# The four sums of each group's down operands on GpSimd, behind its activation products, in place of on VectorE

## The chip, the cores and the metric

One core of a Trainium2 chip runs one program. The time is device microseconds (us) for the whole program; engines are named as in the profile: PE is TensorE (matmuls), PEld its weight loads, DVE VectorE, ACT ScalarE, POOL GpSimd, SP SyncE (here the queue that issues most DMAs).

## What is computed

A two-layer trunk: a gated DeltaNet layer, then a stick-breaking attention layer, 1024 tokens with 16 learned tokens ahead of them (1040), model width 1024. Each layer ends with a feed-forward network, and that is all the change touches:

```
def swiglu(h, w_gate_up, w_down):
    gu = h @ w_gate_up
    return (jax.nn.silu(gu[..., :D_FF]) * gu[..., D_FF:]) @ w_down
```

`D_FF` is 2816. `h` here is already RMS-normalised. All is float32.

## The kernel before

**Seven products in place of eight.** Both feed-forward networks (the kernel calls each a mill; `mill(m)` exists once for every engine) use Strassen-Winograd: operand and weight are cut in 2x2 blocks, and seven block products with some sums give the 2x2 output. A float32 product is itself three fp32r products of high and low halves: ACT rounds to the high half (`RH` for weights, L1452), DVE subtracts it from the whole to get the low half (`RL`, L2023), and a step on PE needs both.

**Pairs, groups and steps.** The gate/up half has 22 pairs `p` (GP = 22): an even pair is 256 columns of gate, written to the buffer `sg`, the odd pair behind it the same columns of up, written to `ua`. Two pairs are a group `g` (11 in each layer). Each pair is seven products or steps, numbered through the network by `STEPS`; each step is 24 matmuls of 260 columns in the first network and 12 of 512 in the second. Pairs 0 and 1 are interleaved (steps 0 to 13); pair 2 begins at step 14. The down half is 12 more pairs from p = 22 on, in three chunks; its first pairs, 22 and 23, are interleaved again, from step 154, which is called N in what follows.

**What follows a step.** PE leaves the product in PSUM. ACT copies the first product of a pair to block (1,0) (`first_sum`, L1459); DVE adds every other product into the blocks (`evict`, L2057). PE may reuse a PSUM place when that is done: in the first network step n needs the eviction of step n-4 (for the first product of a pair: its copy by ACT), in the second of step n-8. Weights are held in rings of 4 and 5 slots, so that ACT and DVE work 3 or 4 steps ahead of PE. A finished gate block is scaled by DVE (L2065), goes through Silu on ACT (L1464) and is scaled again on POOL (L1085); a finished up block is multiplied by it on POOL (`activated`, L1092). These are the activation products. POOL also makes the sums of weight blocks (`weight_sum`, L1079).

**Operands of the down half.** The 2x2 blocks of the product in `ua` are Winograd operands of the down half, with four sums of them: `down_operands(g)`. Before, DVE runs it, in the next pair (L2072, L2073, L2075, L2078): two differences from `ua` to blocks (1,1) and (0,0) of `sg`, whose old content is used up, then two sums in place in `ua`. SP stores all seven in DRAM (`keep_first`, `keep_rest`): L788 the two in `sg`, when two sums are done, and L790 the last two, when all four are. The down half loads them back (`QF`), ACT rounds them (`refill_high`, L1470) and DVE makes the low halves (`refill_low`, L2084).

**What orders the work.** Every engine has its own list of instructions in a fixed order, written out by loops over the step number n; semaphores hold an instruction until what it needs is done, and with it everything behind it on its engine. `f_a` counts activation products, `f_x` the sums of down operands, `st_a` to `st_d` the stores, `f_d` evictions. Stores follow their sums at once: SP has nothing ahead of them. `out_free` says what must be over before a block of a new pair is first written. DVE calls `down_operands(g)` in iteration n = 15, 29 and so on: behind the low half for some steps ahead, before the low half and the eviction of the next iteration. POOL's loop calls weight sums, then activation products due at n.

Of the kernel before, what the change touches and what calls it, by code (L numbers as in the profile page):

```python
# [7 lines left out]
ALU = mybir.AluOpType  # L8
# [107 lines left out]
GP = 2 * FG  # L116
# [80 lines left out]
def trunk(nc, x, meta_tokens, gdn_norm_g, gdn_w_in, gdn_conv_w, gdn_a_log, gdn_dt_bias, gdn_onorm_g,  # L197
# [22 lines left out]
    with ctx:  # L220
# [367 lines left out]
        def since(ended, n):  # L588

            return ended[0], ended[1] + n  # L590
# [11 lines left out]
        def out_free(m, p, b):  # L602

            n = BLOCKS.index(b)
            if p < 2:
                return [(ss_r, R0[P_O] + 2)] if m.layer and p == 0 and b[1] else []
            if p <= GP + 1:
                g = p // 2
                if p % 2 == 0:
                    return [since(m.f_a, 4 * (g - 1) + n + 1) if n in (1, 3) else since(m.st_c, 16 * g)]  # L610
                return [since({0: m.st_a, 1: m.st_d, 2: m.st_b, 3: m.st_d}[n], 16 * g)]
            return [since(m.f_h, INTO_NO[p - 2, n] + 1)]

        def step_done(p, i):
# [278 lines left out]
        def _(pool):  # L893
# [22 lines left out]
            n = 3  # L916
            for v in range(LEVELS):
                b = 1 << v
# [141 lines left out]
            def mill(m):  # L1060
# [26 lines left out]
                def activated(p, n):  # L1087
# [3 lines left out]
                    pool.wait_ge(*since(m.f_r, 4 * g + n + 1))  # L1091
                    pool.tensor_tensor(m.out_block(p, b), m.out_block(p, b), m.out_block(p - 1, b), ALU.mult).then_inc(m.f_a[0], 1)  # L1092

                def into_stream(p, n):

                    b = BLOCKS[n]
                    c, j = divmod(p - GP, 4)
                    pool.wait_ge(*since(m.f_d, COMPLETE[p, b]))
                    if c:
                        pool.wait_ge(*since(m.f_h, INTO_NO[p - 4, n] + 1))  # L1100
                    dst = m.half_stream(2 * j + b[0], b[1])
                    pool.tensor_tensor(dst, dst, m.out_block(p, b), ALU.add).then_inc(m.f_h[0], 1)  # L1102
# [17 lines left out]
                for n in range(4, len(STEPS) + 4):  # L1120
                    for p, i in SUM_AT.get(n, []):
                        weight_sum(p, i)
                    for p, b in FINISH_AT.get(n, []):
                        if p >= GP:
                            into_stream(p, b)
                        elif p % 2:
                            activated(p, b)
                        else:
                            gate_scaled(p, b)

# [535 lines left out]
        def _(dve):  # L1666
# [347 lines left out]
            def mill(m):  # L2014
# [49 lines left out]
                        dve.wait_ge(r_r, R0[ph] + b[1] + 1)  # L2064
                    dve.tensor_tensor(m.out_block(p, b), m.out_block(p, b), m.factor(b[1]), ALU.mult).then_inc(m.f_s[0], 1)  # L2065

                def down_operands(g):

                    p = 2 * g + 1
                    b11, b12, b21, b22 = (m.out_block(p, b) for b in ((0, 0), (0, 1), (1, 0), (1, 1)))  # L2070
                    dve.wait_ge(*since(m.f_a, 4 * g + 4))
                    dve.tensor_tensor(m.out_block(p - 1, (1, 1)), b12, b22, ALU.subtract).then_inc(m.f_x[0], 1)  # L2072
                    dve.tensor_tensor(m.out_block(p - 1, (0, 0)), b12, b11, ALU.subtract).then_inc(m.f_x[0], 1)  # L2073
                    dve.wait_ge(*since(m.f_x, 4 * g + 2))
                    dve.tensor_tensor(b12, b22, m.out_block(p - 1, (0, 0)), ALU.subtract).then_inc(m.f_x[0], 1)  # L2075
                    dve.wait_ge(*since(m.f_x, 4 * g + 3))
                    dve.wait_ge(*since(m.st_a, 16 * (g + 1)))
                    dve.tensor_tensor(b21, b21, b12, ALU.subtract).then_inc(m.f_x[0], 1)  # L2078

                def refill_low(c, i):  # L2080

                    kn = DOWN_K[c][1]
# [34 lines left out]
                for n in range(1, len(STEPS) + 1):  # L2117
                    for w in ahead(n, m.ring):
                        block_low(w)
                    if n == 2:  # L2120
                        dve.wait_ge(*since(m.q_t, 4))
                        for k in range(4):
                            gained_less(5, k, 4 + k, 0, 4)
                        dve.wait_ge(*since(m.q_p, 5))
                        dve.wait_ge(*since(m.q_t, 8))
                        whole_low(4, m.q_b, 4)
                    evict(n - 1)
                    for p in range(0, GP, 2):
                        for b in range(4):
                            if GATE_STEP[p, BLOCKS[b]] == n - 1:  # L2130
                                scaled(p, b)
                    p, i = STEPS[n - 1]
                    if i == 0 and p % 2 == 0 and 2 <= p <= GP:
                        down_operands(p // 2 - 1)
                    if n == 6:
                        whole_low(2, m.q_c, 5)
                    if n == 8:
                        whole_low(5, m.q_c, 6)
                    if n == 9:
                        whole_low(3, m.q_c, 7)  # L2140
                    if n in REFILL_AT:
                        refill_low(*REFILL_AT[n])
                    if m.layer == 0 and n in Y_AT:
                        for t in Y_AT[n]:
                            stream_low(t)
                    if m.layer == 0 and n == len(STEPS) - 1:
                        gain(6, KVN, 16 * (P_KV.slot0[0] + 1))
# [764 lines left out]
```

## Time and profile before

| | |
|---|---|
| median of 3 runs | 2903.98 us (2898.47 to 2909.09) |
| profiled execution | 2907.49 us, of which the span of the instructions is 2905.7 us |
| granted TensorE clock over the span | 0.984 of full speed |
| busy in the span | PE 96%, PEld 87%, DVE 68%, POOL 43%, ACT 38% |
| first network, all steps | about 836 to 1490 us of the span |
| second network, all steps | about 2215 to 2885 us |
| moved by DMA | 289.82 MB, mean 100 GB/s |

An engine's busy share is over the whole span, and stretches of it have different limits. Idle time of an engine counts only where another one ends up waiting for it.

### The profile page before, as it was taken

Reading aid. Unit: us, or ns where it says so; the run is one execution under the profiler, and the core shown is the slowest. Engines: PE = TensorE matmul, PEld = TensorE weight load, DVE = VectorE, ACT = ScalarE, POOL = GpSimd, SP = SyncE. Lnnn points to the kernel's source line nnn. Section 1 sums busy time; section 2 is a strip of 40 time slices with the busy share of each in tenths; the row PEclk is TensorE's granted clock in tenths of the full one; section 3 lists DMA queues with packets and bytes.
Section 4 is the critical chain, followed back from the end, with each engine's and each line's share of the span. In section 5 each row is a group of like instructions: output and inputs, shape, how many; then the busy total and the mean of one; then the engine's idle time right before and its main releaser. Section 6 shows DMA issues by size and latency. Waiting matters only on the chain. (4 is left out here: it accounts for less than half of the span.)

```text
span 2905.7 us, 48520 instructions
## 1 busy us (share of the span) xinstructions
PE 2789.6 (96%) x19378; PEld 2527.1 (87%) x19378; DVE 1972.0 (68%) x2514; ACT 1100.9 (38%) x1968; POOL 1254.1 (43%) x1072
## 2 busy tenths in 40 slices
PE   8999989999989999999998999899999999999998
PEld 7999978888989999999998998788887788887776
DVE  6767536777456777777777444477747888888776
ACT  4211235555443323333434201466734333334333
POOL 2000135665254556555663100233333766664664
PEclk9999989999999999999999999999999999999999
DMA  4333411221202332234431425554310233234432
GB/s 127 90 95 95 119 54 60 73 71 48 70 19 72 109 110 81 99 134 149 147 122 44 147 98 171 144 119 108 82 59 29 95 109 105 87 106 174 155 127 87
DMA packets 214235, 289.82 MB, mean 100 GB/s; under 512 B 9435, under 2 KB 150892, under 8 KB 214012
## 3 DMA queue, kind: packets, MB, share of 16 engines
q1 hardware_dynamic: 203434, 248.42, 27.5%
q0 software_dynamic: 10368, 38.21, 3.9%
q8 instruction: 156, 2.56, 0.4%
q14 instruction: 67, 0.55, 0.1%
q10 hardware_dynamic: 210, 0.07, 0.0%
HBM read 203.56 MB, written 83.12 MB: 99 GB/s over the span
## 5 line engine op out<-in xcount | busy, mean ns | idle before, releaser
L2023 DVE TENSOR_TENSOR RL<-RAW,RH 128x512 fp32r<-128x512 f32 (+1 forms) x408 | 398.0, 976 | 255.1 <-ACT RH L1452 253.4
L1452 ACT ACTIVATE RH<-RAW 128x512 fp32r<-128x512 f32 (+1 forms) x408 | 247.8, 617 | 712.9 <-POOL RAW L1079 271.1
L2680 PE MATMUL PS<-QP,RH 128*128 128x512 f32 x1584 | 497.1, 395 | 0.0
L2683 PE MATMUL PS<-QP,RH 128*128 128x260 f32 x1584 | 417.2, 284 | 0.0
L2682 PE MATMUL PS<-QP,RH 128*128 128x260 f32 x1584 | 416.9, 284 | 0.0
L2680 PEld LDWEIGHTS PS<-QP,RH 128*128 128x128 f32 x1584 | 300.6, 190 | 67.8
L2680 PE MATMUL PS<-QP,RL 128*128 128x512 f32 x792 | 314.7, 397 | 19.0 <-DVE QP L2084 11.7
L2682 PEld LDWEIGHTS PS<-QP,RH 128*128 128x128 f32 x1584 | 302.2, 191 | 0.0
L2683 PEld LDWEIGHTS PS<-QP,RH 128*128 128x128 f32 x1584 | 301.5, 190 | 0.0
L1079 POOL TENSOR_TENSOR RAW<-RAW 128x512 f32<-128x512 f32 (+1 forms) x136 | 206.2, 1517 | 157.0 <-DVE RL L2023 151.7
L2682 PE MATMUL PS<-QP,RL 128*128 128x260 f32 x792 | 226.8, 286 | 26.4 <-DVE RL L2023 11.8
L2276 PE MATMUL PS<-YH,WL 128*128 128x346 f32 (+1 forms) x768 | 247.6, 322 | 3.6 <-DVE WL L1670 3.6
L2278 PE MATMUL PS<-YH,WH 128*128 128x346 f32 (+1 forms) x768 | 246.9, 321 | 0.0
L2277 PE MATMUL PS<-YL,WH 128*128 128x346 f32 (+1 forms) x768 | 246.5, 321 | 0.0
L2683 PE MATMUL PS<-QP,RL 128*128 128x260 f32 x792 | 225.5, 285 | 0.0
L2680 PEld LDWEIGHTS PS<-QP,RL 128*128 128x128 f32 x792 | 150.0, 189 | 59.0 <-issue 17.8
L2682 PEld LDWEIGHTS PS<-QP,RL 128*128 128x128 f32 x792 | 151.3, 191 | 29.4 <-DVE RL L2023 21.0
L953 POOL DMA_DIRECT2D s_in<-obuf x32 | 30.8, 961 | 335.6 <-ACT obuf L1238 335.6
L1079 POOL TENSOR_TENSOR RAW<-TS,RAW 128x512 f32<-128x512 f32 (+1 forms) x68 | 89.0, 1308 | 176.5 <-DVE RL L2023 176.1
L2057 DVE TENSOR_TENSOR sg<-PS,sg 128x520 f32<-128x520 f32 (+1 forms) x240 | 161.5, 685 | 2.9 <-DMA s_a<-sg 2.9
L2057 DVE TENSOR_TENSOR ua<-PS,ua 128x520 f32<-128x520 f32 (+1 forms) x240 | 160.9, 683 | 2.2 <-PE PS L2680 2.1
L1079 POOL TENSOR_TENSOR TS<-RAW 128x512 f32<-128x512 f32 (+1 forms) x68 | 114.2, 1680 | 97.2 <-DMA RAW<-in_ffn_w_gate_up 56.6
(361 smaller groups left out, 7102.8 us busy)
## 6 DMA issues: line engine op xcount, KB each, us to landing
RAW<-in_ffn_w_gate_up SPq DMA_DIRECT2D x44, 1024.0 KB, 5.1
s_in<-obuf POOLq DMA_DIRECT2D x32, 520.0 KB, 4.4
raw<-in_gdn_w_in SPq DMA_DIRECT2D x32, 512.0 KB, 4.1
RAW<-in_ffn_w_down SPq DMA_DIRECT2D x16, 1024.0 KB, 5.4
QF<-s_a SPq DMA_DIRECT2D x12, 1040.0 KB, 8.6
QF<-s_a SPq DMA_DIRECT2D x12, 1024.0 KB, 8.2
s_a<-ua SPq DMA_DIRECT2D x22, 520.0 KB, 2.8
s_a<-ua SPq DMA_DIRECT2D x22, 512.0 KB, 3.2
```

The source lines that it names most:

```text
L953: pool.dma_start(s_in_w[h + s * 8:h + s * 8 + 1].rearrange("t p c j -> p (t c) j"), obuf[:, j % 2, :].rearrange("p (c j) -> p c j", j=C)). ...
L1079: pool.tensor_tensor(out, a, b, op).then_inc(m.f_sum[0], 1)
L1452: act.activation(m.RH[n % m.ring][:, 0:kn, :], m.weight_block(p, i), ACT.Copy).then_inc(m.f_hi[0], 1)
L2023: dve.tensor_tensor(m.RL[n % m.ring][:, 0:kn, :], m.weight_block(p, i), m.RH[n % m.ring][:, 0:kn, :].bitcast(F32), ALU.subtract).then_inc( ...
L2057: dve.tensor_tensor(m.parts(m.out_block(p, w)), z, m.parts(m.out_block(p, r)), ALU.add).then_inc(m.f_d[0], 1)
L2276: pe.matmul(PS[:, bank, 0:n], wl, xh, start=(k == 0), stop=False)
L2277: pe.matmul(PS[:, bank, 0:n], wh, xl, start=False, stop=False)
L2278: m = pe.matmul(PS[:, bank, 0:n], wh, xh, start=False, stop=(k == KT - 1))
L2680: done = pe.matmul(acc, w, x, start=first, stop=last)
L2682: pe.matmul(acc[:, 0, :], w, x[:, 0, :], start=first, stop=last)
L2683: done = pe.matmul(acc[:, 1, :], w, x[:, 1, :], start=first, stop=last)
```

## The change

`down_operands` moves unaltered from DVE's list to POOL's, where it follows the fourth activation product of its group. The first write to a block of the next pairs, which before could rely on DVE's own order behind the sums, gets waits of its own in `out_free`: blocks (0,0) and (1,1) of an even pair wait for three sums, all blocks of an odd pair for four.

```
@@ out_free
             if p <= GP + 1:
                 g = p // 2
                 if p % 2 == 0:
-                    return [since(m.f_a, 4 * (g - 1) + n + 1) if n in (1, 3) else since(m.st_c, 16 * g)]
-                return [since({0: m.st_a, 1: m.st_d, 2: m.st_b, 3: m.st_d}[n], 16 * g)]
+                    return [since(m.f_a, 4 * (g - 1) + n + 1)] if n in (1, 3) else [since(m.st_c, 16 * g), since(m.f_x, 4 * (g - 1) + 3)]
+                return [since({0: m.st_a, 1: m.st_d, 2: m.st_b, 3: m.st_d}[n], 16 * g), since(m.f_x, 4 * (g - 1) + 4)]
@@ gpsimd: mill
+                def down_operands(g):
+
+                    p = 2 * g + 1
+                    b11, b12, b21, b22 = (m.out_block(p, b) for b in ((0, 0), (0, 1), (1, 0), (1, 1)))
+                    pool.wait_ge(*since(m.f_a, 4 * g + 4))
+                    pool.tensor_tensor(m.out_block(p - 1, (1, 1)), b12, b22, ALU.subtract).then_inc(m.f_x[0], 1)
+                    pool.tensor_tensor(m.out_block(p - 1, (0, 0)), b12, b11, ALU.subtract).then_inc(m.f_x[0], 1)
+                    pool.wait_ge(*since(m.f_x, 4 * g + 2))
+                    pool.tensor_tensor(b12, b22, m.out_block(p - 1, (0, 0)), ALU.subtract).then_inc(m.f_x[0], 1)
+                    pool.wait_ge(*since(m.f_x, 4 * g + 3))
+                    pool.wait_ge(*since(m.st_a, 16 * (g + 1)))
+                    pool.tensor_tensor(b21, b21, b12, ALU.subtract).then_inc(m.f_x[0], 1)
...
                             activated(p, b)
+                            if b == 3:
+                                down_operands(p // 2)
@@ vector: mill (down_operands as above, with dve)
...
-                    p, i = STEPS[n - 1]
-                    if i == 0 and p % 2 == 0 and 2 <= p <= GP:
-                        down_operands(p // 2 - 1)
```

It moves 88 instructions (11 groups, 2 networks, 4 each). The lists of PE, ACT and SP stay as they were.

DVE, where pair 2 of the first network begins; `RL` is a low half of weights, `ua` and `sg` with `PS` are evictions. Before:

```order
712 L2023 TENSOR_TENSOR RL_0<-RAW_0,RH_0 128x512
713 L2072 TENSOR_TENSOR sg<-ua 128x520
714 L2073 TENSOR_TENSOR sg<-ua 128x520
715 L2075 TENSOR_TENSOR ua<-ua,sg 128x520
716 L2078 TENSOR_TENSOR ua<-ua 128x520
717 L2023 TENSOR_TENSOR RL_0<-TS_0,RH_0 128x512
718 L2057 TENSOR_TENSOR sg<-PS,sg 128x520
```

After (the lines of DVE's code have other numbers, L2038 for L2023 and L2072 for L2057):

```order
711 L2072 TENSOR_TENSOR ua<-PS,ua 128x520 x2
712 L2038 TENSOR_TENSOR RL_0<-RAW_0,RH_0 128x512
713 L2038 TENSOR_TENSOR RL_0<-TS_0,RH_0 128x512
714 L2072 TENSOR_TENSOR sg<-PS,sg 128x520
715 L2038 TENSOR_TENSOR RL_0<-RAW_0,RH_0 128x512
716 L2072 TENSOR_TENSOR sg<-PS,sg 128x520
```

The low half of step 19 (from `TS`) and the eviction of step 15 stand right behind the low half of step 18.

POOL at the same place; L1085 scales a gate block, L1092 is an activation product, L1079 a weight sum. Before:

```order
298 L1085 TENSOR_TENSOR sg<-sg,rs_both 128x520 x2
299 L1092 TENSOR_TENSOR ua<-ua,sg 128x520 x2
300 L1079 TENSOR_TENSOR RAW_0<-TS_0,RAW_0 128x4x128
301 L1079 TENSOR_TENSOR RAW_0<-RAW_0 128x4x128
302 L1085 TENSOR_TENSOR sg<-sg,rs_both 128x520 x2
```

After:

```order
299 L1092 TENSOR_TENSOR ua<-ua,sg 128x520 x2
300 L1099 TENSOR_TENSOR sg<-ua 128x520
301 L1100 TENSOR_TENSOR sg<-ua 128x520
302 L1102 TENSOR_TENSOR ua<-ua,sg 128x520
303 L1105 TENSOR_TENSOR ua<-ua 128x520
304 L1079 TENSOR_TENSOR RAW_0<-TS_0,RAW_0 128x4x128
305 L1079 TENSOR_TENSOR RAW_0<-RAW_0 128x4x128
```

The weight sums of pair 3 stand behind the four moved sums.

DVE where the down half begins (N + 1 and on), first network; L2084 makes the low half of a loaded down operand. Before:

```order
1054 L2023 TENSOR_TENSOR RL_0<-RAW_0,RH_0 128x512
1055 L2072 TENSOR_TENSOR sg<-ua 128x520
1056 L2073 TENSOR_TENSOR sg<-ua 128x520
1057 L2075 TENSOR_TENSOR ua<-ua,sg 128x520
1058 L2078 TENSOR_TENSOR ua<-ua 128x520
1059 L2084 TENSOR_TENSOR QP_0<-QF_0,QP_0 128x4x520
1060 L2023 TENSOR_TENSOR RL_0<-RAW_0,RH_0 128x512
1061 L2084 TENSOR_TENSOR QP_0<-QF_0,QP_0 128x4x520
```

After:

```order
1014 L2038 TENSOR_TENSOR RL_0<-RAW_0,RH_0 128x512
1015 L2086 TENSOR_TENSOR QP_0<-QF_0,QP_0 128x4x520
1016 L2038 TENSOR_TENSOR RL_0<-RAW_0,RH_0 128x512
1017 L2086 TENSOR_TENSOR QP_0<-QF_0,QP_0 128x4x520
1018 L2038 TENSOR_TENSOR RL_0<-RAW_0,RH_0 128x512
```

The low half of the operand for step N+4 (the first L2084, now L2086) no longer stands behind the sums.

## Rows read from the trace of the kernel before

**Rows 1.** The page: busy time, share of the span and instructions of each engine
```profile
PE 2789.6 (96%) x19378; PEld 2527.1 (87%) x19378; DVE 1972.0 (68%) x2514; ACT 1100.9 (38%) x1968; POOL 1254.1 (43%) x1072
```
**Rows 2.** Busy time by stretch: from:to, length, each engine's busy us, granted clock, DMA
```profile
917.00:930.00 13.00, 7.00 (x40) 6.82 (x40) 8.91 (x14) 1.90 (x3) 3.69 (x3) 0.74 0.53 184
930.00:1300.00 370.00, 370.00 (x3091) 370.00 (x3090) 277.59 (x333) 113.77 (x187) 221.77 (x149) 1.00 0.29 99
1327.00:1337.00 10.00, 6.88 (x46) 6.71 (x44) 7.43 (x7) 5.74 (x7) 1.28 (x1) 0.83 0.28 107
...
1360.00:1370.00 10.00, 8.25 (x69) 8.07 (x68) 6.01 (x9) 3.31 (x6) 8.76 (x7) 1.00 0.00 0
...
2274.00:2283.00 9.00, 6.34 (x22) 4.79 (x21) 8.71 (x14) 2.23 (x4) 1.77 (x2) 0.81 0.70 236
2290.00:2640.00 350.00, 350.00 (x1520) 284.93 (x1519) 293.93 (x331) 111.14 (x183) 219.74 (x147) 1.00 0.32 108
2665.00:2674.00 9.00, 4.63 (x14) 3.67 (x14) 6.46 (x6) 4.01 (x5) 0.13 (x1) 0.81 0.31 117
```
**Rows 3.** The waits, whole span: who waited for whom, us in total, times, longest
```profile
DVE sg L2072 <- POOL ua L1092: 17.3, 5, 7.6
```
**Rows 4.** Timeline, first network, first group: start, us, engine, line, [idle before <-releaser]
```profile
916.89 2.53 POOL L1092 TENSOR_TENSOR ua<-ua,sg 128x520 f32<-128x520 f32 x2
...
919.45 0.70 DVE L2072 TENSOR_TENSOR sg<-ua 128x520 f32<-128x520 f32 x1 [7.58 <-POOL ua L1092]
...
922.75 0.69 DVE L2057 TENSOR_TENSOR sg<-PS,sg 128x520 f32<-128x520 f32 x1
...
923.59 0.56 PE L2682 MATMUL PS<-QH,RL 128*128 128x260 f32 x1 [6.00 <-DVE sg L2057]
```
**Rows 5.** Timeline, second network, first group
```profile
2271.24 2.54 POOL L1092 TENSOR_TENSOR ua<-ua,sg 128x512 f32<-128x512 f32 x2
...
2276.47 0.68 DVE L2023 TENSOR_TENSOR RL<-RAW,RH 128x512 fp32r<-128x512 f32 x1
...
2278.50 1.27 POOL L1079 TENSOR_TENSOR RAW<-TS,RAW 128x512 f32<-128x512 f32 x1 [4.72 <-DVE RL L2023]
```
**Rows 6.** Timeline, first network, last group and start of the down half
```profile
1312.44 2.73 DVE L2084 TENSOR_TENSOR QP<-QF,QP 128x2080 fp32r<-128x2080 f32 x1
...
1312.94 3.39 POOL L1092 TENSOR_TENSOR ua<-ua,sg 128x520 f32<-128x520 f32 x1
...
1322.62 0.68 DVE L2023 TENSOR_TENSOR RL<-RAW,RH 128x512 fp32r<-128x512 f32 x1
...
1322.78 1.68 POOL L1092 TENSOR_TENSOR ua<-ua,sg 128x520 f32<-128x520 f32 x1 [3.47 <-DVE ua L2057]
...
1327.65 0.70 DVE L2078 TENSOR_TENSOR ua<-ua 128x520 f32<-128x520 f32 x1
...
1331.26 0.60 ACT L1459 ACTIVATE ua<-PS 128x520 f32<-128x520 f32 x1 [9.20 <-DMA s_a<-ua]
```
**Rows 7.** Timeline, second network, last group
```profile
2660.52 1.67 POOL L1092 TENSOR_TENSOR ua<-ua,sg 128x512 f32<-128x512 f32 x1 [3.43 <-DVE ua L2057]
...
2669.99 0.60 ACT L1459 ACTIVATE ua<-PS 128x512 f32<-128x512 f32 x1 [9.96 <-DMA s_a<-ua]
...
2672.41 2.29 DVE L2084 TENSOR_TENSOR QP<-QF,QP 128x2048 fp32r<-128x2048 f32 x1 [2.47 <-ACT QP L1470]
```
**Rows 8.** One line's instructions: duration in ns, min/median/max, first and last start
```profile
L2072 DVE TENSOR_TENSOR sg<-ua x22: 693/1776/1780, 919.5 to 2662.2; 128x520 f32<-128x520 f32 x11, 128x512 f32<-128x512 f32 x11
...
L1092 POOL TENSOR_TENSOR ua<-ua,sg x88: 1285/1306/3390, 906.0 to 2660.5; 128x520 f32<-128x520 f32 x44, 128x512 f32<-128x512 f32 x44
```
**Rows 9.** Timeline of POOL, second network, one group inside
```profile
2428.19 1.30 POOL L1079 TENSOR_TENSOR RAW<-TS,RAW 128x512 f32<-128x512 f32 x1 [3.95 <-DVE RL L2023]
2432.57 1.30 POOL L1079 TENSOR_TENSOR RAW<-RAW 128x512 f32<-128x512 f32 x1 [3.08 <-DVE RL L2023]
```
**Rows 10.** The 22 stores that L788 issues: us from issue to landing
```profile
DMA to landing us min/median/max: 2.8/2.8/4.6
```

More of the change, by code:

```diff
@@ L2065, in scaled @@
                     dve.tensor_tensor(m.out_block(p, b), m.out_block(p, b), m.factor(b[1]), ALU.mult).then_inc(m.f_s[0], 1)
[L2067 to L2078, printed above, removed]
                 def refill_low(c, i):
```

## The prediction, made before the changed kernel ran

> **What bounds the kernel now.** The page's first part says that PE is busy 96% of the span [rows 1]. So work taken from DVE (68%) is worth nothing by itself; only time in which PE stands still, or runs at the lower clock, can be won. Where that is, the busy times by stretch tell [rows 2]. In the inside of both gate/up halves PE is busy 370.00 of 370 us and 350.00 of 350 us. Those stretches hold the moved work of 9 and 9 of the 11 groups, and nothing is to be won there. What is left are the four places where a half begins or ends its groups: in 917 to 930 PE is idle 6.0 us, in 1327 to 1337 3.1 us, in 2274 to 2283 2.7 us, in 2665 to 2674 4.4 us. In each the granted clock also falls from 2.4 to 1.2 GHz for a while, behind the idle time: a mean of 0.74 over 13 us is 0.26 x 13 / 0.5 = 6.8 us at the low level, which costs half of that, 3.4 us; the other three cost 1.7 us each. The four places lose 16.2 us idle and 8.5 us by the clock, 24.7 us together: the most that can be won.
>
> The list of waits names one cause [rows 3]: DVE's first sum waited 17.3 us, in five groups, for POOL's activation products. The timelines of the four places show what it does, and a second wait, ACT's for the last store.
>
> At the first group DVE sits 7.58 us in front of L2072 until POOL's fourth product ends at 919.42, then does four sums, alone 0.7 us each, then the low half and the eviction of step 15 at 922.75 that PE waits for; PE resumes at 923.59 [rows 4]. In the second network PE waits for the low half of step 20, which DVE makes at 2276.47, also behind the sums [rows 5].
>
> At the last group DVE has the sums, the fourth from 1327.65 to 1328.35, ahead of the L2084 that PE needs for step N+4. ACT waits 9.20 us with L1459 for the store of the fourth sum; behind it stand the rounding of the operand for N+6 and then DVE's next L2084 [rows 6]. The second network is alike: 9.96 us, and that L2084 at 2672.41 [rows 7].
>
> **The change part by part.** What leaves DVE: 88 instructions. Alone one takes 0.70 us [rows 4], beside POOL's work 1.78 us (the median of L2072), so a group costs DVE up to 2 x 1.78 + 2 x 0.70 = 5.0 us. What comes to POOL: 88 instructions of the same shape as L1092, whose median is 1.3 us [rows 8], so 5.2 us a group and, with some of them held up, up to 4 x 1.7 = 6.8 us.
>
> *Inside the halves: 0.* The cover is POOL's idle time. Behind the fourth product it waits 3.95 and 3.08 us for DVE before two weight sums, 7.0 us in all [rows 9], and 5.2 to 6.8 us fit in. The weight sum behind is then at most some 3 us late; the step it feeds is the ninth from the start of the even pair, and PE, at 2.77 us a step (350 us / 1520 matmuls x 12 [rows 2]), needs some 19 us from the end of the pair's first step, at which the products are done, to that step. The store of two sums can leave 2.6 us after the fourth product; now it leaves about 4 us after it. So nothing becomes late for PE. If the cover were gone, each us over 7.0 would cost at most 1 us a group.
>
> *First group, first network: 2.6 us won.* The wait does not go. With the sums gone, DVE makes the low half of step 19 early, but its next instruction, the eviction of step 15, is the first write to block (0,1) of `sg`, which the fourth product still reads. So DVE waits for the same product. That one ends about 0.4 us later than 919.42, since the low half now falls in POOL's run: 919.85. Eviction 0.69 us and 0.15 us to PE: step 19 starts at 920.7, 2.9 us earlier. Late next is the eviction of step 16, which needs the store of two sums: 919.85 + 2 x 1.3 = 922.5, landing 2.8 us later [rows 10] at 925.4, so step 20 starts at about 926.2. Before, step 19 ran at the low clock from 923.59 on and step 20 started at 928.9. That is 2.7 us; I take 2.6. If the clock stays low as long as before, 1.2 us of it is lost again; if the eviction alone decided, it would be 4. Ends: 1.4 and 4 us won.
>
> *First group, second network: 0.* The stall on step 20 goes: its low half is free of the products. But step 22 needs a weight sum of pair 3, which now stands behind the four sums: fourth product 2273.78, or 2274.4 with the same delay by DVE; four sums with one held up, 5.8 us, to 2280.2; the weight sum 1.27 us [rows 5] to 2281.5; high half 0.6 and low half 0.7 us with the gaps between: step 22 at 2283.0. Before it started at 2277.2 + 2 x 2.77 + 1.7 (clock) = 2284.4. The new idle time of 2.9 us in front of it is like the old one, behind which the clock fell for a loss of 1.7 us. 1.4 won and 1.7 lost: I take 0. Ends: 1.4 us won (the clock holds), 1 us lost (the store or the clock come worse).
>
> *Last group, first network: 3.8 us lost.* L2084 for step N+4 is made 5 us sooner and PE's stall at 1327.6 goes. But the end of the place is set by ACT's L1459 at 1331.26: behind it come the rounding, the next L2084, and then DVE without a pause up to the low half that lets SP load the weights of pair 24, and for these PE waits again in 1360 to 1370, 1.75 us [rows 2]. So what counts is when the fourth sum is done. Before: 1328.35. Now: the fourth product ends at 1324.46, and DVE, free since 1323.30, has issued its L2084 before POOL comes to the first sum; it is served first. What that does to POOL the rows show: beside L2084 at 1312.44 an L1092 took 3.39 us in place of 1.3 [rows 6]. So: 1324.46, L2084 2.2 us, first sum 1.2, one low half 0.6 between, three sums 3.75: 1332.2. The store lands 2.9 us later, at 1335.1 for 1331.26: 3.8 us later. Ends: 1.1 us (four times 1.29 us behind 1324.42, nothing held up) and 5.5 us (as I take it, and the longer idle time of PE costs another 1.7 us of clock).
>
> By the Trainium skill (SBUF — State Buffer, "Who interferes with whom") a DVE instruction with two SBUF inputs and a GpSimd instruction that reads SBUF exclude each other, and the second to issue blocks until the first has finished. By that rule this term is the 3.8 us; without it, 1.1 us. The 3.39 us agree with the rule.
>
> *Last group, second network: 1.8 us lost.* The same from 2662.19: L2084 2.15, sums and one low half 5.55, 2669.9, and 2.8 us to land: L1459 at 2672.8 in place of 2669.99 [rows 7]. But here the old stall of 4.4 us and its clock cost more than ACT's chain: L2084 for step N+6 was done at 2674.7, and PE came to that step only at 2669.5 + 2 x 2.77 + 1.7 = 2676.7. Now 2677.5 is the earliest, and the clock, which falls behind the longer idle time, costs about 1 us more: 2678.5. Ends: 1.6 us won (sums unhindered, 2675.1) and 4 us lost.
>
> **Sum.** -2.6 + 0 + 3.8 + 1.8 = +3.0 us. Best ends together: -4 - 1.4 + 1.1 - 1.6 = -5.9; worst: -1.4 + 1.0 + 5.5 + 4.0 = +9.1 us. Against the profiled execution that is 2907.49 + 3.0 = 2910.5; its 2907.49 is 3.5 us over the median of the runs, so the median should go from 2904.0 to 2907.0. A measurement tells about 0.3%, 8.7 us, from no change.
>
> **The rivals.**
> *A, slower: the sums lie on the path at GpSimd's speed.* If POOL's order, not its load, decided in every group, each moved instruction would cost the difference between 1.306 and 0.70 us: 88 x 0.61 = 54 us, 2958. It decides from the point where the four sums take more than POOL's idle 7.0 us, or where the weight sum comes 19 us late. Against it: 5.2 to 6.8 us, and POOL busy 220 of 350 us. For it: weight sums now queue behind. The Trainium skill (GPSIMD Engine Reference, "Engine selection") says to keep elementwise work on VectorE, as GpSimd is about twice as slow with two inputs; the ratio in the rows, 1.9, agrees, and this rival is what the rule would cost. 4%.
> *B, slower: the ends in full.* Both last groups at their worst end and little at the starts: +9 to +11 us, 2914. For it: ACT already waits 9.20 and 9.96 us for the store in these places. It decides when L1459 starts over 4 us later than now. 14%.
> *C, the sums unhindered on POOL:* the best ends, -5.9 us, 2898. Against it: the 3.39 us. 12%.
> *D, faster: all four stalls go*, as the removed wait of 17.3 us suggests. -24.7 us, 2879. Against it: DVE's next write needs the same product, and the stores come later at the ends. 4%.
> My forecast has the rest, 66%.
>
> **How the numbers follow.** The time is that of the forecast, 2907. The forecast and C lie within 0.3% but for a few in 100 of the forecast that fall over it, by the spread of 5 us in the runs shown; of B somewhat more than half is beyond +8.7 us. Slower: 4 + 8 + 4 = 16%. Faster: D and a few of C, 6%. The same: 78%. The range reaches from C's end to just beyond B: 2897 to 2915.
>
> **What would show it.** DVE's busy time falls by some 80 to 110 us and POOL's rises by 115 to 150; PE stays busy without a gap inside both halves. At the first group the eviction of step 15 shows a wait of several us for L1092, and the next for the store. PE's stall in front of N+4 is gone and a longer one stands in front of N+5 or N+6. L1459 for pair 23 starts 2.8 to 3.8 us later against the fourth product than before. I am wrong if PE shows gaps at every group (A), if L1459 is as early as before (C), or if the starts win more than 5 us.

## The result, and the profile after

| | before | changed kernel |
|---|---|---|
| median | 2905.66 us (20 runs, 2898.47 to 2910.51) | 2911.2 us (20 runs, 2905.77 to 2915.13) |
| span of the profiled execution | 2905.7 us | 2907.5 us |
| ratio of the times | | 1.0021, 95% interval 1.0014 to 1.0028 |

The change costs 5.5 us (4 to 8 by the interval): slower by a little, under the 0.3% that the prediction counts as the same. The forecast was +3.0 us. The busy times of the whole span, from the page of the changed kernel:

```profile
PE 2790.3 (96%) x19378; PEld 2527.3 (87%) x19378; DVE 1932.1 (66%) x2426; ACT 1096.8 (38%) x1968; POOL 1391.8 (48%) x1160
```

POOL's busy time rises by 137.7 us against [rows 1]; DVE's falls by only 39.9 us. The stretches of [rows 2] in the changed kernel, same columns:

```profile
917.00:930.00 13.00, 8.89 (x61) 8.74 (x62) 5.47 (x8) 1.79 (x3) 8.62 (x7) 0.87 0.52 176
930.00:1300.00 370.00, 370.00 (x3091) 370.00 (x3090) 270.89 (x300) 115.44 (x188) 277.48 (x187) 1.00 0.30 102
1327.00:1337.00 10.00, 4.59 (x25) 4.41 (x24) 1.84 (x1) 4.30 (x5) 5.12 (x5) 0.77 0.28 107
...
2290.00:2640.00 350.00, 350.00 (x1520) 284.94 (x1519) 268.99 (x293) 106.25 (x183) 274.52 (x183) 1.00 0.32 108
```

PE is busy 370.00 of 370 and 350.00 of 350 us inside the halves, as before: PE neither wins nor loses time there. The start of the first network has less idle time (4.1 us for 6.0), its last group more (5.4 us for 3.1). The changed kernel's timeline of the first network's first group:

```profile
916.18 2.53 POOL L1092 TENSOR_TENSOR ua<-ua,sg 128x520 f32<-128x520 f32 x2
918.84 0.70 DVE L2072 TENSOR_TENSOR sg<-PS,sg 128x520 f32<-128x520 f32 x1 [6.30 <-POOL ua L1092]
919.68 0.56 PE L2681 MATMUL PS<-QH,RL 128*128 128x260 f32 x1 [3.02 <-DVE sg L2072]
924.77 0.70 DVE L2072 TENSOR_TENSOR sg<-PS,sg 128x520 f32<-128x520 f32 x1 [4.14 <-DMA s_a<-sg]
925.62 0.36 PE L2681 MATMUL PS<-QP,RL 128*128 128x260 f32 x1 [1.43 <-DVE sg L2072]
```

DVE's wait for the activation product did not go. It moved from the first sum [rows 4] to the eviction of step 15 (L2072 is `evict` now), and a second wait, for the store of two sums, follows. PE waits twice, 3.0 and 1.4 us. In the second network's first group:

```profile
2278.16 1.26 POOL L1079 TENSOR_TENSOR RAW<-TS,RAW 128x512 f32<-128x512 f32 x1
2278.45 0.69 DVE L2072 TENSOR_TENSOR sg<-PS,sg 128x512 f32<-128x512 f32 x1 [4.14 <-DMA s_a<-sg]
2279.45 0.63 ACT L1467 ACTIVATE RH<-RAW 128x512 fp32r<-128x512 f32 x1 [14.28 <-POOL RAW L1079]
2280.12 0.69 DVE L2038 TENSOR_TENSOR RL<-RAW,RH 128x512 fp32r<-128x512 f32 x1
2280.86 0.50 PE L2679 MATMUL PS<-QP,RL 128*128 128x512 f32 x1 [2.65 <-DVE RL L2038]
```

ACT's high half waits for the weight sum that now stands behind four sums on POOL, and DVE, a few tenths earlier, for the store. The last group of the first network (L2086 is the low half of a down operand, L1099 the first sum, L1105 the fourth, L1474 ACT's copy of pair 23's first product):

```profile
1320.32 1.68 POOL L1092 TENSOR_TENSOR ua<-ua,sg 128x520 f32<-128x520 f32 x1 [3.48 <-DVE ua L2072]
1320.76 3.42 DVE L2086 TENSOR_TENSOR QP<-QF,QP 128x2080 fp32r<-128x2080 f32 x1
1322.08 3.29 POOL L1099 TENSOR_TENSOR sg<-ua 128x520 f32<-128x520 f32 x1
...
1328.56 1.28 POOL L1105 TENSOR_TENSOR ua<-ua 128x520 f32<-128x520 f32 x1
...
1332.70 0.60 ACT L1474 ACTIVATE ua<-PS 128x520 f32<-128x520 f32 x1 [13.10 <-DMA s_a<-ua]
...
1333.45 0.56 PE L2681 MATMUL PS<-QP,RL 128*128 128x260 f32 x1 [5.41 <-ACT ua L1474]
```

The first sum takes 3.29 us where one alone takes 1.30: it starts beside L2086, which ends at 1324.18, and is over 1.19 us later. From the end of the fourth product (1322.00) to ACT's copy there pass 10.70 us; before they were 6.80 [rows 6]. The second network's last group is alike:

```profile
2659.88 1.66 POOL L1092 TENSOR_TENSOR ua<-ua,sg 128x512 f32<-128x512 f32 x1 [3.43 <-DVE ua L2072]
2660.32 3.37 DVE L2086 TENSOR_TENSOR QP<-QF,QP 128x2048 fp32r<-128x2048 f32 x1
2661.62 3.22 POOL L1099 TENSOR_TENSOR sg<-ua 128x512 f32<-128x512 f32 x1
...
2672.09 0.60 ACT L1474 ACTIVATE ua<-PS 128x512 f32<-128x512 f32 x1 [12.70 <-DMA s_a<-ua]
...
2676.96 0.77 PE L2679 MATMUL PS<-QP,RL 128*128 128x512 f32 x1 [5.43 <-DVE QP L2086]
```

10.55 us from the product's end (2661.54) to the copy, for 7.80 before [rows 7].

**The four places as a ledger.** ACT copies the first product of every pair. How far such a copy is shifted against the profile of before shows where time comes and goes. "Start" is what the shift changes from pair 2 to pair 4 (in the second network to pair 6), "inside" from there to pair 20, "ahead of 22" from 20 to 22, "end" from 22 to 23.

| us | start | inside | ahead of 22 | end |
|---|---|---|---|---|
| first network | -2.04 | 0.00 | +0.62 | +3.90 |
| second network | +0.26 | -0.01 | +0.96 | +2.73 |

The sum is +6.4 us; the medians differ by 5.5. The two profiled spans differ by only 1.8, because the execution of before lost more in stages that the change doesn't touch, among them a fall of the granted clock to 1.2 GHz for 3.4 us at 1450.8 that the changed kernel's profile doesn't have.

The ledger compares one profile with one, and the time at the low clock differs between profiles. At the first start PE stands still for 6.0 us in before and for 6.2 us with only groups 1 to 9 on POOL (below); of the time at the low clock, 6.8 us in both, PE works through 5.0 us in one and 3.1 in the other. That is the -0.8 that the table below has for that kernel, in a place where nothing was edited. So a single entry is sure to about 1 us, unless the same value comes back in several kernels.

**What lies ahead of pair 22.** In both profiles this time is PE's wait ahead of step N, 1.87 us before and 2.81 us now in the second network:

```profile
2638.43 0.37 SPq L767 DMA_DIRECT2D RAW<-in_ffn_w_down  x1
...
2651.49 0.47 PE L2680 MATMUL PS<-QP,RL 128*128 128x512 f32 x1 [1.87 <-DVE QP L2084]
```

```profile
2639.08 0.37 SPq L767 DMA_DIRECT2D RAW<-in_ffn_w_down  x1
...
2650.84 0.47 PE L2679 MATMUL PS<-QP,RL 128*128 128x512 f32 x1 [2.81 <-DVE QP L2086]
```

The first load of down weights is issued as soon as DVE has made the last low half out of the buffer that it overwrites (`next_raw` waits for `f_lo`), and ACT then waits for this load. The pairs inside run 1.59 us sooner in the changed kernel; against them its load is issued 2.2 us later. It landed within 5.2 us where that of before took 6.5, which is why only 1.0 us of it reached PE.

### The profile page after: what moved, and what is told of

Read it like the earlier page. It is cut to its first block and busy times, and to the rows that moved or that the text cites. A ratio compares the mean times of both kernels' runs of the same rounds, so it can differ in the third digit from the quotient of the medians.

```text
span 2907.5 us, 48652 instructions
## 1 busy us (share of the span) xinstructions
PE 2790.3 (96%) x19378; PEld 2527.3 (87%) x19378; DVE 1932.1 (66%) x2426; ACT 1096.8 (38%) x1968; POOL 1391.8 (48%) x1160
## 5 line engine op out<-in xcount | busy, mean ns | idle before, releaser
L2038 DVE TENSOR_TENSOR RL<-RAW,RH 128x512 fp32r<-128x512 f32 (+1 forms) x408 | 440.2, 1080 | 270.2 <-ACT RH L1467 269.7
L1079 POOL TENSOR_TENSOR RAW<-RAW 128x512 f32<-128x512 f32 (+1 forms) x136 | 205.0, 1509 | 136.0 <-DVE RL L2038 130.7
L2072 DVE TENSOR_TENSOR sg<-PS,sg 128x520 f32<-128x520 f32 (+1 forms) x240 | 161.4, 684 | 29.8 <-DMA s_a<-sg 18.5
L2072 DVE TENSOR_TENSOR ua<-PS,ua 128x520 f32<-128x520 f32 (+1 forms) x240 | 160.9, 683 | 2.2 <-PE PS L2679 2.2
L1079 POOL TENSOR_TENSOR TS<-RAW 128x512 f32<-128x512 f32 (+1 forms) x68 | 112.5, 1655 | 95.0 <-DMA RAW<-in_ffn_w_gate_up 55.3
L2168 DVE TENSOR_TENSOR_SCAN PB<-PB 128x1040 f32<-128x1040 f32 (+3 forms) x64 | 123.1, 1923 | 48.7 <-POOL PB L1163 47.6
```

Of the source, the lines that this page charges most:

```text
L1079: pool.tensor_tensor(out, a, b, op).then_inc(m.f_sum[0], 1)
L2038: dve.tensor_tensor(m.RL[n % m.ring][:, 0:kn, :], m.weight_block(p, i), m.RH[n % m.ring][:, 0:kn, :].bitcast(F32), ALU.subtract).then_inc( ...
L2072: dve.tensor_tensor(m.parts(m.out_block(p, w)), z, m.parts(m.out_block(p, r)), ALU.add).then_inc(m.f_d[0], 1)
L2168: dve.tensor_tensor_scan(P, P, P, 1.0, ALU.mult, ALU.bypass).then_inc(t_p, 1)
```

## Experiments

### Which groups carry the loss: four kernels

All four are the changed kernel with a table of the groups whose sums are on POOL; the others have them on DVE, in the place of before.

```
+ON_POOL_G = {0: [...], 1: [...]}
-                            if b == 3:
+                            if b == 3 and p // 2 in ON_POOL_G[m.layer]:
                                 down_operands(p // 2)
@@ vector: mill (down_operands as in the kernel before)
+                    p, i = STEPS[n - 1]
+                    if i == 0 and p % 2 == 0 and 2 <= p <= GP and p // 2 - 1 not in ON_POOL_G[m.layer]:
+                        down_operands(p // 2 - 1)
```

The lists are, for both networks: 0 to 9 (e1_last_on_dve), only 10 (e2_last_on_pool), only 0 (e3_first_on_pool), 1 to 9 (e4_inner_on_pool).

> The changed kernel, with the sums of the last group (10) of both networks left on VectorE as before; groups 0 to 9 on GpSimd. Theory 'ends': the loss sits at the two last groups. The start of ACT's copy for pair 23 lies 6.8 us (first network) and 7.8 us (second) behind the end of the last activation product, as before, in place of 10.7 and 10.5 us; the time falls to about 2 us under the kernel before (0.9993), 7 to 8 us under the changed one. Rival 'load' (GpSimd's extra work in all groups costs the time): 10/11 of the loss stays, +5 us against the kernel before.

> Only the sums of the last group of both networks on GpSimd, groups 0 to 9 on VectorE. 'Ends': +6 to +8 us against the kernel before (1.0021 to 1.0028), with 3.9 us more between the last product and ACT's copy for pair 23 in the first network and 2.7 us more in the second, PE's stall ahead of step N+4 gone. It also tells where the 0.6 and 1.0 us come from that the changed kernel loses already ahead of pair 22: if they are gone here, they belong to the groups before. 'Load': under +1 us.

> Only the sums of the first group of both networks on GpSimd. 'Ends' with its starts: 2.0 us won at the start of the first network (pair 4 begins 2.0 us sooner against pair 2), 0.3 us lost in the second, so -1.8 us, 0.9994, seen in the trace and hardly in the times. 'Load': +0.5 us.

> Only groups 1 to 9 of both networks on GpSimd; first and last on VectorE. 'Ends': no change inside (the copies for pairs 4 to 20 stay at the same distance to 0.05 us), and at most the 0.6 and 1.0 us ahead of pair 22: +0 to +1.6 us. 'Load': +4.5 us, with gaps on PE inside the halves or the copies drifting apart by 0.2 us a group.

Measured; the shifts as in the ledger above, first/second network; "copy" is the time from the last activation product to ACT's copy of pair 23's first product:

| on POOL | median, us | ratio to before (95%) | start | ahead of 22 | end | copy |
|---|---|---|---|---|---|---|
| 0 to 9 | 2905.16 | 1.0002 (0.9994 to 1.0011) | -2.1/+0.2 | +0.2/+0.5 | 0.0/0.0 | 6.8/7.8 |
| 10 | 2914.19 | 1.0035 (1.0021 to 1.0048) | +0.1/-1.4 | -0.2/+0.4 | +3.9/+2.7 | 10.7/10.5 |
| 0 | 2903.12 | 0.9996 (0.9987 to 1.0004) | -2.0/+0.2 | +0.1/+0.3 | 0.0/0.0 | 6.8/7.8 |
| 1 to 9 | 2906.77 | 1.0005 (0.9995 to 1.0014) | -0.8/-1.3 | +0.5/+1.8 | 0.0/0.0 | 6.8/7.8 |

(before beside them: 2905.64 us, 27 runs.) The loss at the end is there exactly where group 10 is on POOL, at the same size to 0.03 us, and it is all that is slower by more than the interval. The load theory falls with it: it wanted +5 us with 0 to 9, where the interval ends at +3.2, +4.5 us with 1 to 9, where it ends at +4.1, and under +1 us with group 10 alone, which cost 8.5 us. That is also more than the 6 to 8 us foreseen for this kernel; its interval, 6 to 14 us, holds both. The gain of 2.0 us at the first start is there where group 0 is. Inside, the shift is constant to 0.02 us in all four.

The loss ahead of pair 22 has its cause in the inner groups. In the second network the load of the down weights is issued, against the pairs inside, 1.8 us later than before with 0 to 9 and with 1 to 9 on POOL, and to 0.01 us at the old time with group 0 or group 10 alone (2.2 us later in the changed kernel); in the first network it is 0.4 us later in the former and unchanged in the latter. The load took 5.2 to 6.9 us to land, so what reaches PE varies, from 0.5 to 1.8 us; with 1 to 9 it is 2.3 us in the two networks, over the 1.6 foreseen. With only group 10 on POOL, the profile has the two rows

```profile
1324.64 3.27 POOL L1100 TENSOR_TENSOR sg<-ua 128x520 f32<-128x520 f32 x1
...
2662.51 3.22 POOL L1100 TENSOR_TENSOR sg<-ua 128x512 f32<-128x512 f32 x1
```

(L1100 is the first sum there): the long first sum doesn't need the other groups. The start of the second network differs by 1.6 us between kernels that show nearly the same stall there. In the kernels with group 10 alone and 1 to 9 no fall of the clock stands behind it; in before, in the changed kernel and with groups 0 to 9 or group 0 on POOL, 3.4 us at 1.2 GHz do.

The end of the second network has a second measure. Up to the copy of pair 24 the shift grows from that of pair 22 by 2.7 us in the changed kernel and 3.6 us with group 10 alone, but by 0.9, 1.1 and 1.0 us in the three kernels whose last group is as before. Behind the same stall of 4.4 us ahead of N+4, PE works through 3.4 us at the low clock in the profile of before and through 5.2 us with 0 to 9. Against those three the move of group 10 costs PE 1.7 and 2.6 us there.

### Why the first sum is long

The changed kernel, all 88 sums on POOL, but the low half for N+4 is held back on DVE until the last group's sums are done:

```
                     kn = DOWN_K[c][1]
+                    if (c, i) == (0, 2):
+                        dve.wait_ge(*since(m.f_x, 44))
```

> The changed kernel, all 88 sums on POOL, but DVE's low half for step N+4 (refill_low(0, 2), L2086 in the changed kernel) waits until the four sums of the last group are done. Theory (the two engines exclude each other: the first sum took 3.29 and 3.22 us because it stood beside that low half of 3.4 us): the first sum falls to 1.3 to 1.8 us, and from the end of the last activation product to ACT's copy of pair 23's first product there pass 8.0 to 9.0 us in place of 10.70 (first network) and 10.55 (second). Rival (sums at the ends are slow for another reason, such as the loads of the down half): it stays at 10 us or more. Price in either case: the low half for N+4 comes later than in the changed kernel, and PE's stall moves back in front of N+4. Time within 4 us of the changed kernel either way.

```profile
1320.38 1.68 POOL L1092 TENSOR_TENSOR ua<-ua,sg 128x520 f32<-128x520 f32 x1 [3.48 <-DVE ua L2072]
1322.15 1.33 POOL L1099 TENSOR_TENSOR sg<-ua 128x520 f32<-128x520 f32 x1
1323.43 1.32 POOL L1100 TENSOR_TENSOR sg<-ua 128x520 f32<-128x520 f32 x1
1324.83 1.29 POOL L1102 TENSOR_TENSOR ua<-ua,sg 128x520 f32<-128x520 f32 x1
1326.19 1.28 POOL L1105 TENSOR_TENSOR ua<-ua 128x520 f32<-128x520 f32 x1
1327.51 3.37 DVE L2088 TENSOR_TENSOR QP<-QF,QP 128x2080 fp32r<-128x2080 f32 x1 [6.60 <-POOL ua L1105]
1330.35 0.60 ACT L1474 ACTIVATE ua<-PS 128x520 f32<-128x520 f32 x1 [10.69 <-DMA s_a<-ua]
1331.02 0.56 PE L2683 MATMUL PS<-QP,RL 128*128 128x260 f32 x1 [5.79 <-ACT ua L1474]
```

In this timeline of the first network's last group all four sums take 1.28 to 1.33 us and the copy comes 8.29 us behind the product, for 10.70; in the second network 1.26 to 1.29 us and 8.13, for 10.55. So 2.4 us of the loss in each network is DVE's work beside the sums: 1.96 us of it the low half beside the first sum (3.29 to 1.33), 0.44 the next low half of weights beside the second (1.76 to 1.32), since the wait holds back that one too. What remains is the difference of the four sums: from the end of the product to that of the fourth sum 5.41 us on POOL, 3.89 on DVE before, in the first network; 5.31 and 4.94 in the second. It is no more than that, although a sum alone takes 1.3 us on POOL and 0.70 on DVE, because before one or two of DVE's sums ran beside POOL's weight sums and took 1.8 us each. By the Trainium skill (SBUF — State Buffer, "Who interferes with whom") the second of two such instructions to issue blocks until the first has finished; this run and the 1.19 us behind 1324.18 agree with it. The price foreseen came too: PE stands still for 5.8 us ahead of N+4. The median is 2908.82 us, ratio 1.0009 (0.9998 to 1.0019). That is 2.4 us under the changed kernel, though the two intervals overlap, and not below the kernel before.

### A candidate

Groups 0 to 9 on POOL, with two edits in the second network alone:

```
@@ gpsimd: down_operands, ahead of the third sum
+                    if m.layer and g == 0:
+                        weight_sum(3, 1)
@@ vector: the last group's sums, behind the low half for N+4
+                        if m.layer and REFILL_AT[n] == (0, 2):
+                            down_operands(10)
```

> A candidate and a test of the starts. Sums of groups 0 to 9 on POOL, of the last group on DVE as before, with two more edits in the second network: the weight sum of pair 3 that step 22 needs is put between the second and the third sum of group 0 on POOL; and in the last group DVE makes the low half for N+4 ahead of its four sums. Theory (at the first group of the second network step 22 waits for a weight sum that stands behind four sums): PE's stall there is 1.5 to 3 us shorter than in the kernel with only groups 0 to 9 on POOL, and the copies from pair 4 on come 1 to 3 us earlier. Rival (the store or the low halves decide): no shift. At the last group, as only DVE's work of 0.7 us a sum stands behind 2.3 us of low half: PE's wait ahead of N+4 goes and the copy of pair 23's first product comes 0 to 3 us later against the product. Time by the theory 2900 to 2903 us, against 2905.6 before and 2911.2 for the change.

The median is 2907.57 us, ratio 1.0007 (0.9996 to 1.0017): no gain, a miss. At the start the weight sum came early enough, yet the stall only fell from 2.65 to 2.34 us, for the rival's reason. The timeline there:

```profile
2273.28 0.63 ACT L1471 ACTIVATE RH<-RAW 128x512 fp32r<-128x512 f32 x1 [11.57 <-POOL RAW L1080]
...
2275.00 0.69 DVE L2076 TENSOR_TENSOR sg<-PS,sg 128x512 f32<-128x512 f32 x1 [4.15 <-DMA s_a<-sg]
2275.73 0.69 DVE L2084 TENSOR_TENSOR sg<-sg,rs_h 128x512 f32<-128x512 f32 x1
2276.34 0.69 DVE L2042 TENSOR_TENSOR RL<-RAW,RH 128x512 fp32r<-128x512 f32 x1
...
2277.08 0.50 PE L2701 MATMUL PS<-QP,RL 128*128 128x512 f32 x1 [2.34 <-DVE RL L2042]
```

The high half is ready at 2273.9, but DVE's low half stands behind the eviction that waits for the store of two sums. Both paths are nearly equally long, so taking one away wins 0.3 us. At the end PE's wait ahead of N+4 went, as expected, but one of 4.7 us came ahead of N+6. The low half now in front of the sums ended 2.15 us behind the product, and the copy came 9.84 us behind it, 2.0 us later than before, within what was expected. The sums themselves took as long as before, the first two 1.78 and 1.77 us beside POOL's weight sums.

### How deep is the cover inside?

The forecast of 0 inside the halves held, but a 0 doesn't tell how near the edge is. Here POOL gets extra subtractions between the third and fourth sum of groups 1 to 9, into memory that nothing reads; FILL is 2, 4 and 8. `summed` is the count of `f_x` with them in it.

```
+                    if 0 < g < 10:
+                        w = 256 if m.layer else 448
+                        for k in range(FILL * (1 + m.layer)):
+                            x, n = summed(m, g, 3)
+                            pool.wait_ge(x, n + k)
+                            pool.tensor_tensor(m.spare[:, 0:w], b22[:, 0:w], b22[:, 0:w], ALU.subtract).then_inc(m.f_x[0], 1)
```

> How deep is the cover on POOL? The changed kernel with POOL's work between the third and fourth sum of groups 1 to 9 made longer: per group 4 more subtractions of 128x448 (first network), 8 of 128x256 (second), into memory that nothing reads, each waiting for the one ahead: about 5 to 7 us a group. POOL is busy some 30 us of the 40 us of a group now (277.5 us in 370, 274.5 in 350), so this makes 35 to 37. Theory (POOL has its idle time, and what it makes is needed some 19 us later): the loss is 0 to 6 us over all 18 groups, and PE stays busy without a gap inside the halves. Rival (the cover is only the 7.0 us in front of the two weight sums, already used up by 5.2 to 6.8 us of sums): each us counts, 18 x 5 = 90 us or more.

> As the run with 4, but twice the work: 8 subtractions of 128x448 and 16 of 128x256 a group, 10 to 14 us more a group, so that POOL would be busy 40 to 44 us of the 40.2 (first network) and 38.7 us (second) that a group takes. Theory: POOL becomes the bound in these 18 groups; what is over counts in full: 10 to 90 us slower, more in the second network. Rival (the cover is only 7.0 us): 180 us or more.

The run with 2 followed from the results of these two:

> The changed kernel with half the extra work of the run with 4: per group 1 to 9 two subtractions of 128x448 (first network, about 2.4 us) or four of 128x256 (second, about 2.9 us) between POOL's third and fourth sum. With 4 and 8 a group of the first network became 0.97 and 5.0 us longer for 4.83 and 9.21 us added, one of the second 4.4 and 9.9 us for 5.9 and 11.5, of which the clock took 1.7 to 3.4. Theory (a fixed depth: what the changed kernel leaves of the cover is 3.9 us in the first network and 1.9 to 2.5 us in the second): no loss in the nine groups of the first, 0.4 to 1.0 us in each of the second and perhaps 1.7 us each for the clock: 4 to 9 us without the clock, up to 25 with it. Rival (each added us counts, nothing is left of the cover): 9 x 2.4 + 9 x 2.9 = 48 us, plus the clock.

| FILL | median, us (ratio, 95%) | added a group, first/second network | a group became longer by |
|---|---|---|---|
| 2 | 2934.35 (1.0096, 1.0079 to 1.0113) | 2.4/2.8 us | 0.00/1.66 us |
| 4 | 2969.19 (1.0219, 1.0200 to 1.0239) | 4.8/5.9 us | 0.97/4.4 us |
| 8 | 3052.22 (1.0507, 1.0484 to 1.0530) | 9.2/11.5 us | 5.1/9.8 us |

(A group takes 40.25 us in the first network of the changed kernel, 38.73 in the second; means of the groups inside, the last figure without one group that became 18.8 us longer.) What is added is the run of L1115 in POOL's timeline, with the gap behind it, here with 4 in the second network:

```profile
2364.29 1.30 POOL L1109 TENSOR_TENSOR ua<-ua,sg 128x512 f32<-128x512 f32 x1
2365.66 5.78 POOL L1115 TENSOR_TENSOR ua_pad<-ua 128x256 f32<-128x256 f32 x8
2371.52 1.29 POOL L1120 TENSOR_TENSOR ua<-ua 128x512 f32<-128x512 f32 x1
...
2374.14 1.28 POOL L1086 TENSOR_TENSOR RAW<-RAW 128x512 f32<-128x512 f32 x1
2375.50 1.26 POOL L1086 TENSOR_TENSOR RAW<-TS,RAW 128x512 f32<-128x512 f32 x1
2376.80 0.63 ACT L1482 ACTIVATE RH<-RAW 128x512 fp32r<-128x512 f32 x1 [15.16 <-POOL RAW L1086]
2377.46 0.69 DVE L2053 TENSOR_TENSOR RL<-RAW,RH 128x512 fp32r<-128x512 f32 x1 [8.56 <-ACT RH L1482]
2378.20 0.80 PE L2694 MATMUL PS<-QP,RL 128*128 128x512 f32 x1 [3.38 <-DVE RL L2053]
```

The weight sums behind the sums are late, then ACT's high half, DVE's low half and PE. My theory (0 to 6 us in all with 4) fell: it was +58 us against the changed kernel. The rival (90 us or more) was too high as well. With 8 it was +141 us, between my 10 to 90 and the rival's 180 or more: both missed. With 2 neither account held: +23 us, inside my 4 to 25, but that end of it counted on falls of the clock, and none fell inside; without them the theory had 0.4 to 1.0 us a group where it was 1.66. Some 19 us arise between pairs 4 and 23 of the second network: nine groups lose 9 x 1.66 = 15 us, and most of the other 4 are lost between pairs 20 and 22, at the border to the down half. Some 5 us lie where nothing was edited, 3 of them ahead of pair 2 of the first network. In the first network what the changed kernel leaves of the cover is 4.8 - 0.97 = 3.9 us, in the second 2.8 - 1.7 = 1.1 (with 4 and 8: 1.5 and 1.7, with part of those losses at the low clock). Beyond it nearly each added us counts. The four sums themselves take 6.06 us in the mean of the groups inside, in either network of the changed kernel, so the whole cover was 10 and 7.2 us a group. POOL has idle time left even so. Inside the second network, with 4, the stretch and then the list of waits:

```profile
2340.00:2640.00 300.00, 278.78 (x1164) 222.68 (x1163) 199.82 (x224) 78.97 (x138) 246.69 (x196) 0.97 0.27 92
```

```profile
ACT RH L1482 <- POOL RAW L1086: 133.2, 14, 15.2
DVE RL L2053 <- ACT RH L1482: 75.4, 20, 9.3
POOL RAW L1086 <- DVE RL L2053: 45.6, 21, 2.7
```

POOL is busy 82% of this stretch, and the waits go round in a ring: ACT waits for POOL's weight sum, DVE for ACT, and POOL's next weight sum for DVE's low half, which frees the place in the buffer. That this ring sets the length of a group beyond the cover is my reading of these rows; no run took a member of it away alone. Which step stalls differs from run to run: with 4 the first network shows PE waiting for an eviction that waited for the store.

## Why the prediction came out as it did

The number is inside the range, 4.2 us over the likeliest value (of which 1.7 us is that the kernel before itself came out at 2905.66 rather than 2904.0). The sign and the place of the main loss are as told; what the sum lacked is a term ahead of pair 22, which it put at nothing. Step by step:

- *Inside the halves, 0:* right for PE inside, to 0.02 us. But "so nothing becomes late for PE" was wrong at the border to the down half: the lateness of DVE's low halves, which PE doesn't feel inside, holds back the first load of the down weights by 2.2 us in the second network and 0.4 in the first, and the ledger has +0.62 and +0.96 us ahead of pair 22. This is the largest piece that the sum of +3.0 lacked. POOL's idle 7.0 us as the measure of the cover was close (7.2 us in the second network, 10 in the first). The second point, that a weight sum has 19 us, was no bound at all: in the second network its third weight sum ends 10.8 us behind the fourth product in the changed kernel and 13.2 us in the run with 2 (2351.4 to 2364.6), and there the groups were losing already. The room left was 1.1 us a group in the second network, where the text spoke as if there were plenty. Rival A's point of decision, "more than POOL's idle 7.0 us", held, and it stood nearer than a chance of 4% suggests: a little over 1 us more of work on POOL in each group would have begun it in the second network.
- *First group, first network, 2.6 won:* -2.04. The mechanism is as told, both waits included: product at 918.7, eviction behind it, store landing for 924.77. The shortfall is the size of a term, within its bounds of 1.4 and 4. One reading of the clock was too high: of the 6.8 us at 1.2 GHz before, from 921.7 to 928.6, PE stood still until 923.59, so it cost 2.5 us and not 3.4, and the most that could be won was 23.8 us and not 24.7.
- *First group, second network, 0:* +0.26, within bounds. The weight sum behind the sums was named as what would be late; the store is as late as the weight sum, which the text had only as a way to its worse end.
- *Last group, first network, 3.8 lost:* +3.90 (the pair of numbers 10.70 and 6.80). The chain is as it was written: low half first, first sum blocked, three more, store, copy. It was put at 1332.2 - 1324.46 = 7.7 us for the fourth sum and took 1329.84 - 1322.00 = 7.8.
  PE's stall ahead of N+4 went, and one of 5.4 us came ahead of N+5.
- *Last group, second network, 1.8 lost:* +2.73 in the ledger. ACT's copy was put 2.8 us later, which is what it is (10.55 for 7.80). Step N+6 was put 0.8 us later and is 1.0 us later against pair 22 (2676.96 for 2676.56, at shifts of -0.63 and 0). The clock was put 1 us dearer: behind the new stall of 5.43 us PE works through 3.7 us at the low clock, 1.8 us lost behind the start of N+6, where before that loss lay ahead of it. So the ledger's 2.7 is a clock term of 1.8 for 1.0. Against the three kernels with the last group as before, where the old stall cost more by the clock, the same move is 1.7 us, as forecast. One profile of each kernel can't decide between the two.
- *Not foreseen: 0.6 and 1.0 us ahead of pair 22.* As told above, the load of the down weights is late where the inner groups are on POOL (0.5 and 1.8 us with groups 1 to 9 alone, 0.2 and 0.5 with 0 to 9) and not with group 0 alone (0.1 and 0.3). The time of issue is the same in all such kernels to 0.5 us; how long the load takes to land is luck.
- *DVE's busy time falls by 80 to 110 us:* wrong, 39.9. The sums are gone, but the low halves got longer. Of the kernel before and, below it, the changed kernel, the group of DVE's low halves (busy us, mean ns | idle before):

```profile
L2023 DVE TENSOR_TENSOR RL<-RAW,RH 128x512 fp32r<-128x512 f32 (+1 forms) x408 | 398.0, 976 | 255.1 <-ACT RH L1452 253.4
```

```profile
L2038 DVE TENSOR_TENSOR RL<-RAW,RH 128x512 fp32r<-128x512 f32 (+1 forms) x408 | 440.2, 1080 | 270.2 <-ACT RH L1467 269.7
```

42 us more in these 408 and 13.5 in the 68 that read `TS` (69.8 to 83.3 us). POOL's new work sits where DVE makes low halves, and by the runs on the first sum one of two such neighbours waits. POOL's +137.7 us was inside its 115 to 150.

The rivals: B had the right sign, and the changed kernel is nearer to the forecast than to its +9 to +11; C fell, since the first sum was blocked; D fell, since the next write needs the same product.

## What to carry to other kernels

A wait in a list names the instruction that stands there, not the one that will when it is gone: ask what on that engine needs the same thing next. When work moves to an engine that a neighbour excludes, price it by the rows where both meet, here 3.3 us for 1.3, and look first at the few places with no slack, the ends. Lateness that slack hides in a loop is still there when the loop ends: ask what the next stage waits for, here a load of weights issued 2.2 us later. A predicted 0 should be tried with added work of known size, because here 2.8 us more in each group of the second network cost 15 us there and some 4 us more, mostly at its border.

## What the hardware showed that was not expected

- Moving two-input work from DVE to POOL gave DVE back only 40 of the 103 us that the four lines had taken there (36.9, 35.9, 15.3 and 15.3 us): the low halves left on it ran 11% longer on the mean (976 to 1080 ns).
- Behind a stall of PE of 2.3 to 2.7 us, at the same place in the second network, the granted clock fell to 1.2 GHz for 3.4 us in six of the eight kernels without added work and not in two, the ones with stalls of 2.69 and 2.70 us; the fall costs 1.7 us. Behind stalls of 4.4 us, with the last group as before, the low level lasted 3.4 us in one profile and 6.8 us in three. Differences of that size between two single profiles say nothing about an edit.
